# Experts taken in a ranked, spread order, and five weight pieces loaded earlier

**Profiler page.** One profiled execution on the slowest core, in us unless ns is written; L12 is line 12 of the kernel. 1 busy time (PEld: TensorE's weight loads), 2 busy tenths in 40 slices (PEclk: granted clock), 3 DMA queues, 4 the chain that ended last, 5 costly groups with the idle time before them and its releaser, 6 DMA issues.

```text
span 1250.6 us, 28017 instructions
## 1 busy us (share of the span) xinstructions
PE 997.6 (80%) x10675; PEld 492.7 (39%) x10676; DVE 472.3 (38%) x1212; ACT 165.3 (13%) x286; POOL 12.1 (1%) x39
## 2 busy tenths in 40 slices
PE   3899999988986775658979999998566699667775
PEld 1667777763341231212424443353122144322332
DVE  1886887885231221112323333333111142212223
ACT  2221223041110000001001111201000010101011
POOL 1100000000000000000000000000000000000000
PEclk9899999998997798878989999999778899978999
DMA  9987875799999999999999999569999999999996
GB/s 345 378 290 248 288 246 196 224 406 423 425 425 426 424 426 426 425 424 426 400 379 427 426 395 427 236 247 425 424 426 427 424 427 424 424 426 426 424 424 264
DMA packets 73053, 474.43 MB, mean 379 GB/s; under 512 B 7528, under 2 KB 9512, under 8 KB 39052
## 3 DMA queue, kind: packets, MB, share of 16 engines
q1 hardware_dynamic: 69904, 469.39, 91.6%
q10 hardware_dynamic: 2588, 3.03, 0.9%
q0 software_dynamic: 480, 0.83, 0.3%
HBM read 472.17 MB, written 1.06 MB: 378 GB/s over the span
## 4 chain that ended last, share of the span: by engine, by line
PE 48%; DMA 24%; SPq 15%; DVE 7%; issue 4%; ACT 1%; DVEq 0%; ACTq 0%
PE bank L1850 18%; PE acc L1478 11%; DMA gate_up<-in_w_gate_up_dram 10%; PE bank L1880 9%; SPq L404 9%; DMA down<-in_w_gate_up_dram 8%; SPq L416 4%; DMA gate_up<-in_w_ada_dram 3%; DMA gate_up<-in_w_down_dram 3%; PE bank L1788 3%; PE acc L1801 2%; DVE mod L1375 1%; PE bank L1500 1%; DVE mod L1400 1%; SPq L393 1%
## 5 line engine op out<-in xcount | busy, mean ns | idle before, releaser
L1850 PE MATMUL bank<-gate_up,mod 128*32 128x512 f32 x2128 | 289.6, 675 | 115.7 <-DMA gate_up<-in_w_gate_up_dram 90.9
L1850 PEld LDWEIGHTS bank<-gate_up,mod 128*32 128x32 f32 x2128 | 68.1, 118 | 291.9 <-issue 162.7
L1880 PE MATMUL bank<-gate_up,mod 128*32 128x256 f32 x2272 | 134.9, 382 | 39.2 <-DVE mod L1391 24.0
L1372 DVE STREAM_TRANSPOSE front<-bank 128x256 f32<-128x256 f32 x50 | 22.5, 450 | 360.1 <-PE bank L1850 360.1
L1478 PE MATMUL acc<-gate_up_r 128*128 128x512 f32 (+1 forms) x544 | 133.9, 392 | 4.8 <-DVE gate_up_r L838 3.1
L810 ACT ACTIVATE front<-front 128x256 f32<-128x256 f32 x50 | 20.8, 417 | 846.6 <-DVE front L1377 846.6
L1850 PE MATMUL bank<-down,mod 128*32 128x512 f32 x768 | 100.1, 646 | 28.4 <-DMA down<-in_w_gate_up_dram 23.5
L1478 PEld LDWEIGHTS acc<-gate_up_r 128*128 128x128 f32 x544 | 99.5, 190 | 31.0 <-issue 5.7
L1880 PEld LDWEIGHTS bank<-gate_up,mod 128*32 128x32 f32 x2272 | 69.8, 110 | 99.2 <-issue 26.2
L1340 DVE TENSOR_SCALAR front<-front 128x2 f32 (+1 forms) x101 | 22.7, 224 | 137.4 <-issue 137.4
L373 DVE TENSOR_TENSOR gate_up_r<-gate_up,gate_up_r 128x4096 fp32r<-128x4096 f32 (+1 forms) x18 | 73.2, 4069 | 0.6
(11 more groups left out here) (317 smaller groups left out, 759.2 us busy)
## 6 DMA issues: line engine op xcount, KB each, us to landing
gate_up<-in_w_gate_up_dram SPq DMA_DIRECT2D x87, 2048.0 KB, 38.6
gate_up<-in_w_down_dram SPq DMA_DIRECT2D x96, 1024.0 KB, 32.0
down<-in_w_gate_up_dram SPq DMA_DIRECT2D x21, 2048.0 KB, 33.8
gate_up<-in_w_ada_dram SPq DMA_DIRECT2D x12, 2048.0 KB, 13.3
x_room<-in_w_gate_up_dram SPq DMA_DIRECT2D x12, 2048.0 KB, 37.3
down<-in_w_down_dram SPq DMA_DIRECT2D x22, 1024.0 KB, 35.6
gate_up<-in_w_in_dram SPq DMA_DIRECT2D x9, 2048.0 KB, 9.1
gate_up<-in_w_gate_up_dram SPq DMA_DIRECT2D x12, 1024.0 KB, 9.6
```

The lines of the kernel that those rows point to most:

```text
L1372: dve.transpose(g_cap, chunk_cols(banks[4][:, 0:HW])).then_inc(ev("g_turned"), 1)
L1850: last = pe.matmul(banks[4][q * BM:(q + 1) * BM, :], xT[:, k * BM:(k + 1) * BM], w.rearrange("p a (i q n) -> p q a i n", q=NG, n=2 * BM)[: ...
L1880: last = pe.matmul(banks[7][q * BM:(q + 1) * BM, 0:HW], hidT[:, k * BM:(k + 1) * BM], in_groups(w[:, k % 2, :])[:, q], start=(k == 0), sto ...
```

**Starting point.**

- median of 3 runs: 1254.56 us (1253.42 to 1256.02)
- the profiled execution: 1252.33 us, span 1250.6 us
- TensorE busy: 997.6 us (80%)
- VectorE busy: 472.3 us (38%)
- DMA moved: 474.43 MB, mean 379 GB/s
- expert blocks: 50 (the results of the second layer are taken 50 times)
- first product of the first expert: at 296.41 us
- mean granted clock of TensorE: 0.927

**Task.**

```python
h2 = rms_norm(x, g_norm2) * (1.0 + sc2) + sh2
logits = h2 @ w_router + b_router
top_v, top_e = lax.top_k(logits, 4)          # 4 of 32 experts for each position
gate = softmax(top_v)
# for each expert e, on the positions that chose it:
gu = xblk @ w_gate_up[e] + b_gate_up[e]      # 1024 x 2048
g = minimum(gu[:, :1024], 7.0); u = clip(gu[:, 1024:], -7.0, 7.0)
hid = g * sigmoid(1.702 * g) * (u + 1.0)
y = hid @ w_down[e] + b_down[e]              # 1024 x 1024
x = x + gt2 * (sum over the four experts of gate * y)
out = rms_norm(x, g_final)
```

**Patch.** Experts 0 and 1 stay first. The other 30 are ranked by their number of blocks, larger first: keys are compared all with all, and a product with ones counts how many are larger. Rank r gets place 11 r - 10, taken back by multiples of 30 into the places from 2 on, so that consecutive ranks lie 11 places apart and the smallest is last. Products with comparison matrices then give first blocks and tables by place, and blocks are now numbered in that order, which drops one table read. Pieces 6, 7 and 16, 15, and 21 are loaded within the dense stage; to make room, the router's constants, `quarter_ident` and some activations live elsewhere, and the products `ada11` and their rows move from the end of the dense stage to between the attention steps. `start_acc` (the x products into the accumulator) moves too, and piece 17 goes later.

```diff
-    z_order += [f"out{j}t{t}" for j in range(2) for t in range(TILES)] + ["part11", "am11"]
-    r_order = ["logit_parts", "logits", "rank", "counts", "starts", "etab"]
+    z_order += [f"out{j}t{t}" for j in range(2) for t in range(TILES)]
+    r_order = ["logit_parts", "logits", "rank", "counts", "ranks", "starts", "not_used", "tables"]
...
-        yaT, ybT, mT, h2T = as_T(v_buf), as_T(q_buf), hT, hT
+        yaT, ybT = as_T(v_buf), as_T(q_buf)
+        mT = h2T = yaT
...
                     load_ada(j, f"ada{j - 1}")
+                if names[i] == "gb0":
+                    item_used(sp, "ada11")
+                    first_loads((6, 7))
+                if names[i] == "gb1":
+                    first_loads((16,))
+                if names[i] == "oa0":
+                    t_wait(sp, "o3")
+                    first_loads((15,))
+                    z_wait(sp, "am11")
+                    z_gone(sp, "gb1t1")
+                    first_loads((21,))
...
-            first_loads((17, 19, 4))
+            first_loads((19, 4))
...
-            item_used(sp, "ada11")
-            first_loads((6, 7))
             sp.wait_ge(ev("h2_ready"), 2 * TILES)
             first_loads((18,))
             z_wait(sp, "logit_parts")
-            first_loads((16,))
-            z_wait(sp, "logits")
-            first_loads((21,))
+            first_loads((17,))
             sp.wait_ge(ev("acc_set"), 1)
             first_loads((20,))
-            z_wait(sp, "etab")
-            first_loads((15,))
...
+            def key_of(cols, blocks):
+                return dve.scalar_tensor_tensor(key[:, cols], blocks, float(GMAX), bonus[:, cols], ALU.mult, ALU.add)
+            key_of(slice(E, E + 2), nbT[:, 0:2])
+            link(key_of(slice(0, E), nbB[0:E, :]))
+            dve.tensor_scalar(larger, key[:, 0:E], key[:, E:E + 1], None, ALU.is_lt).then_inc(ev("keys_ready"), 1)
...
-            def last_is_least():
...
+            def places():
+
+                bank = z_wait(dve, "ranks")
+                rank = bank[0:E, 0:E + 2]
+                dve.scalar_tensor_tensor(rough, rank, 11.0, shift, ALU.mult, ALU.add)
+                step = dve.tensor_scalar(place, rank, 11.0 / 30, -26.5 / 30, ALU.mult, ALU.add)
+                step.then_inc(z_free[z_use("ranks")[0]], 1)
+                z_gone(dve, "ranks")
+                link(dve.tensor_scalar(place, place, BIG, None, ALU.add))
+                link(dve.tensor_scalar(place, place, BIG, -30.0, ALU.subtract, ALU.mult))
+                link(dve.tensor_tensor(place, place, rough, ALU.add))
+                for dst, op in ((after, ALU.is_gt), (from_on, ALU.is_ge)):
+                    last = dve.tensor_scalar(dst, row_of.unsqueeze(1).to_broadcast([E, NQT, E]), col_of, None, op)
+                last.then_inc(ev("places_ready"), 1)
...
-            def places_of_blocks():
...
             attend(1)
+            ada(11)
             rows_times("gb1", 0, h_parts)
...
             attend(2)
+            late_rows(11)
...
             for t in range(TILES):
+                if t == 1:
+                    for name in z_order[-NZ:]:
+                        z_gone(pe, name)
+                    pe.wait_ge(ev("x2_ready"), TILES)
+                    start_acc(0)
+                    start_acc(1)
...
-                if t == 0:
-                    ada(11)
-            late_rows(11)
...
-            start_acc(0)
-            start_acc(1)
+            start_acc(2)
...
+            pe.wait_ge(ev("keys_ready"), 1)
+            bank = z_open("ranks")
+            pe.matmul(bank[0:E, 0:E], ones[0:E, 0:E], larger, start=True, stop=True, skip_group_check=True)
+            last = pe.matmul(bank[0:E, E:E + 2], larger, ones[0:E, 0:2], start=True, stop=True, skip_group_check=True)
+            z_put(last, "ranks")
...
+            pe.wait_ge(ev("columns_ready"), 1)
+            bank = z_open("tables")
+            pe.matmul(bank[0:E, 0:3 * E], ones[0:E, 0:E], by_place, start=True, stop=True, skip_group_check=True)
```

More of the change, by code:

```diff
@@ L50 @@
 EVENTS = ("acc_done", "acc_set", "ada_added", "ada_made", "angle_ready", "bias_part_ready", "bias_rest_ready",
-          "c_act_ready", "cmp_ready", "comb_done", "consts", "counters", "mul2_ready", "x2_half", "counts_ready", "crep_ready",
+          "c_act_ready", "keys_ready", "places_ready", "columns_ready", "comb_done", "consts", "counters", "mul2_ready", "x2_half",
+          "crep_ready",
           "down_used", "ex_ready", "exp_done", "g_ready", "gates_ready", "gt_done", "gT_ready",
@@ L197, in bass_hybrid_layer @@
         crep = room[:, 1536:1792].rearrange("p (k q) -> p k q", k=KC)
+        tri, ones = mod[:, 6, :], mod[:, 7, :]
+        wr = mod[:, 8:10, :].rearrange("p i (k e) -> p (i k) e", e=E)
         ident = sb("ident", [P, P])
-        quarter_ident = room[:, 1792:1824]
+        quarter_ident = front[:, 3072:3104]
         quarter_head = room[:, 1824:1856]
         def part(j):
-            if j == 11:
-                return bias_ring[:, 0, :]
             room = spare[:, 2048:3072] if j < 8 else h2[:, 1, :]
@@ L217, in bass_hybrid_layer @@
         iota_q = cut(BM)
-        iota_g = cut(GMAX)
-        slot_base = cut(GMAX)
-        block_hot = cut(GMAX)
+        slot_base = cut(GMAX + NG * 2)
+        block_hot = cut(GMAX + NG * 2)
         slots_gates = cut(4 * E).rearrange("p (e n) -> p e n", n=4)
@@ L238, in bass_hybrid_layer @@
         negtop, esum = cut(TILES), cut(TILES)
-        nbB, stB, enB = cut(E), cut(E), cut(E)
+        nbB, stB = cut(E), cut(E)
         nbT = cut(P)[0:E, :]
-        block_e, cmp = cut(GMAX), cut(GMAX)
-        key, least, moved, lasts = cut(E), cut(E), cut(E), cut(4 * E).rearrange("p (r e) -> p r e", r=4)
-        steps_at, one, few = cut(2 * GMAX).rearrange("p (r g) -> p r g", r=2), cut(1), cut(8)
+        iota_g = cut(GMAX + NG * 2)
+        numbers = cut(E)[0:E, :]
+        bonus, shift, key, rough, place = (cut(E + 2)[0:E, :] for _ in range(5))
+        larger = cut(E)[0:E, :]
+        after, from_on = (cut(P)[0:E, :].rearrange("p (q e) -> p q e", q=NQT) for _ in range(2))
+        by_place = cut(3 * E)[0:E, :]
+        blocks_by_place = cut(E)[0:1, :]
         logit_parts = cut(S)
         ncol = cut(4)
[L246 to L252, removed]
+        assert at[0] <= 3 * D
+        table = sb("table", [1, GMAX + 5 * E + 4], I32)
+        ORDER_AT = GMAX + 4 * E + 4
         GU_AT, DOWN_AT, TOTAL_AT = GMAX + 2 * E, GMAX + 3 * E, GMAX + 4 * E
@@ L274, in bass_hybrid_layer @@
         bs = late_col(H)
+        other_half = bs[:, 0:TILES]
         pos_f = col(TILES)
@@ L465, in load_bias, with first_loads @@
                                  dense[i][2].to_broadcast([P, cols])).then_inc(bias_in[i % 2], 16)
+            def first_loads(slots):
+                for slot in slots:
+                    first_load(sp, slot)
             item_used(sp, "ada1")
@@ L598, in _ @@
             pool.wait_ge(ev("w_upper_ready"), 8)
+            pool.dma_start(br, b_router[0:1, :].to_broadcast([P, E])).then_inc(route_in, 16)
+            pool.wait_ge(mod_stored, 16)
             pool.dma_start(wr, w_router[0].rearrange("(k p) e -> p k e", p=P)).then_inc(route_in, 16)
-            pool.dma_start(br, b_router[0:1, :].to_broadcast([P, E])).then_inc(route_in, 16)
+            pool.memset(tri, 1.0).then_inc(ev("pool_steps"), 1)
+            pool.memset(ones, 1.0).then_inc(ev("pool_steps"), 1)
+            pool.wait_ge(ev("pool_steps"), 4 + HALF)
+            pool.affine_select(out=tri, in_=tri, compare_op=ALU.is_gt, fill=0.0, base=0,
+                               pattern=[[1, P]], channel_multiplier=-1).then_inc(ev("route_consts"), 1)
+            pool.wait_ge(ev("merged_ready"), 4)
+            pool.tensor_tensor(quarter_ident, ident[:, 0:QR], ident[:, QR:2 * QR], ALU.add).then_inc(ev("route_consts"), 1)
+            for q in (2, 3):
+                pool.wait_ge(ev("route_consts"), q)
+                pool.tensor_tensor(quarter_ident, quarter_ident, ident[:, q * QR:(q + 1) * QR], ALU.add)\
+                    .then_inc(ev("route_consts"), 1)
             pool.wait_ge(ev("h2_ready"), 2 * TILES)
@@ L610, in _ @@
[L610 to L616, removed]
+            pool.iota(bonus[:, 0:E], pattern=[[-1, E]], base=0, channel_multiplier=0,
+                      allow_small_or_imprecise_dtypes=True).then_inc(ev("pool_steps"), 1)
@@ new lines, in _ @@
+            pool.iota(bonus[:, E:E + 2], pattern=[[0, 2]], base=0, channel_multiplier=-1,
+                      allow_small_or_imprecise_dtypes=True).then_inc(ev("pool_steps"), 1)
+            pool.memset(shift, -10.0).then_inc(ev("pool_steps"), 1)
+            pool.iota(numbers, pattern=[[0, E]], base=0, channel_multiplier=1,
+                      allow_small_or_imprecise_dtypes=True).then_inc(ev("counters"), 1)
+            for e in range(2):
+                pool.wait_ge(ev("pool_steps"), 7 + HALF + 4 * e)
+                for column, first in ((bonus, 2.0e6 - 1.0e6 * e), (shift, -30.0 - 10.0 * e)):
```

(136 more changed lines are left out.)

33 lines of the change are left out of this document (5 added, 28 removed).

**Predicted.** From slice 9 on the weight stream was taken to bound the kernel. 1254.6 us less 28 for spreading large experts and 5 for early pieces, 0 for the ranking, gave 1221.6 us; predicted 1221 us, range 1209 to 1237.

**Effect.** Change in run time: -1.7%.

The changed kernel takes 1233.11 us in the median (1232.2 to 1234.38) against 1254.0 us: a ratio of 0.983, 95% interval 0.981 to 0.984. That is 20.9 us less, where about 33 us were forecast; the time lies inside the forecast range. The profiled execution took 1232.2 us, its span is 1230.1 us (before 1250.6).

What follows compares the result with a forecast made beforehand.

Steps and rivals of the forecast that it cites:

- stops of it, 34.7 us in all: Expert stage: the weight stream falls short in slices 19, 20, 23, 25 and 26, by 34.7 us of transfer.
- what a lone five-block expert still costs: Expert stage, experts spread: about 62 us of computing against 54 us of ring lead leaves 4 to 8 us; 28 us off.
- one of four blocks fits: Expert stage: a lone expert of four blocks fits within the ring's lead of about 54 us.
- The early pieces and the start: Dense stage: five pieces loaded in slices 5 to 7, 12.3 us of transfer, of which 5 us count as saved.
- the moved products: Ranking chain before the experts: the x products leave it, counted together with the new ranking as 0 us.
- The forecast pause of a full ring: Before the first expert: ring full before TensorE starts at 296 us, refills wait; only 5 of 12 us count.
- The ranking for nothing: Before the experts: the ranking replaces one serial chain by another and x products leave it, 0 us.
- The way to the other side: Dense stage to experts: delayed output projections, experts about 10 us later, stall nearly as before; 1258 us, slower 0.04.

**Why the prediction was right in direction and too large in size.**

**What bounds the kernel, and the main cause.** The prediction said that the weight stream bounds the expert stage and that stops of it, 34.7 us in all, come where large experts stand close together. That was right. (A stretch lacks the transfer that it would have needed to reach 426 GB/s, the rate of the full slices.) The main cause of the 20.9 us is the order of the experts: with everything else of the change kept and only the old order put back, the kernel took 1250.7 us against 1233.1 us, so the order is worth 17.6 us, give or take 1 us, as the kernel before took 1255.0 us beside the one and 1254.0 us beside the other. With the old order the stretch from 780 to 850 us moved 261 GB/s, as before the change; spread, the slices of the expert stage lack 16.0 us in place of 34.7. The same experts ranked but side by side took 1311.3 us. The Trainium skill, page "Perfetto Trace Analysis", section "Optimization Strategy", says that where the most contended engine changes over time, interleaving the regimes may help; the trace agrees: a five-block expert keeps TensorE busy for 65 us, a single-block one has about 14 us of work (8.8 us in the first layer and 5.3 in the second) against 12 pieces x 2.46 = 29.5 us of loading, and mixing the two at equal bytes and equal blocks gave those 17.6 us. Between 860 and 905 us of the changed kernel, where experts of one block run, TensorE is busy for 26.59 of 45 us, at a granted clock of 0.73, and the stream is full:

```profile
860.00:905.00 45.00, 26.59 (x236) 7.65 (x240) 5.95 (x21) 1.70 (x2) 0.00 (x0) 0.73 1.01 427
```

**The step that was mis-sized most: what a lone five-block expert still costs.** The weights pass through a ring of 22 rooms of 1 MB, a piece each. For the largest expert, of five blocks, the prediction set 62 us of computing after its last gate-up piece against 22 x 2.46 = 54 us of ring, kept 4 to 8 us of stall and took off 28 us. Measured, that expert still costs 14.9 us between 650 and 700 us, and the order gave 17.6 us. Both sides of the comparison were off. The expert computes for 65 us after that piece, not 62, as the sum had left out what the first block still does with it (628.87 to 632.31 us). And the ring let in less than 22 pieces: 65 us less 14.9 is 50 us of transfer, between 20 and 21 pieces. A window of the changed kernel:

```profile
628.87:690.00 61.13, 57.16 (x796) 26.02 (x800) 22.45 (x77) 8.50 (x10) 0.00 (x0) 1.00 0.85 354
```

From 685 to 690 us nothing moves, so the 22 rooms behind that last gate-up piece are full; yet since it landed only 354 x 61.13 = 21.6 MB have moved, 20.6 pieces. So 1.4 of the 22 had been moved before it landed, as transfers overlap. This is worked out from the trace, no run tried it. With that expert held to four blocks, its other rows left out, the same stretch lacked 1.5 us and the kernel took 1222.2 us. So "one of four blocks fits" was right.

**The early pieces and the start: 5 us forecast, 4.3 us measured, by a wrong account.** The prediction took 5 of 12.3 us for the five pieces, since the ring would be full before the first expert, and 0 us for the moved products. The rest of the change with the old order measured 4.3 us, so the sum held, by luck: two misses, of 4.0 and 4.7 us, cancelled. The five pieces alone are worth more, 9.0 us: with them loaded late, the kernel took 1242.1 us. The forecast pause of a full ring is there (369 and 159 GB/s from 295 to 305 us) and costs 4 us. The other 5 or so (9.0 - 4.3 = 4.7 us) are spent elsewhere in the change, in a step that the prediction had put at nothing. The traces show two things there, neither tried by itself.

The first is piece 17, early before and late now, 2.46 us of transfer; the diff shows it, and the prediction did not count it. The second is `ada11`. Before, it ran in gaps in which TensorE waited for VectorE. The kernel before, TensorE in order of time (idle before each in brackets):

```profile
273.06 1.32 PE L1734 MATMUL bank<-ident,h 128*128 128x128 f32 x8 [1.41 <-DVE h L1203]
274.31 1.92 PE L1500 MATMUL acc<-gate_up,x_room 128*32 128x512 f32 x16
277.92 1.32 PE L1734 MATMUL bank<-ident,h 128*128 128x128 f32 x8 [1.69 <-DVE h L1203]
279.17 0.66 PE L1511 MATMUL acc<-x_room 128*32 128x128 f32 x8
```

Now it stands in the full dense stage. The chain that ended last, of the kernel before and then of the changed one (`ada11` is L1513, its rows are L1524):

```profile
183.96 1.01 PE bank L1665 x8
184.97 5.71 PE acc L1478 x24
```

```profile
184.35 1.01 PE bank L1678 x8
185.37 1.85 PE acc L1513 x16
187.22 5.67 PE acc L1491 x24
...
201.53 0.36 PE acc L1524 x8
```

These 2.2 us are on the chain of the changed kernel; on the chain of the kernel before the same products are not. From there on the whole dense stage of the changed kernel is later. Its end:

```profile
275.87 1.32 PE L1755 MATMUL bank<-ident,h 128*128 128x128 f32 x8 [0.36 <-DVE h L1224]
...
280.72 1.32 PE L1755 MATMUL bank<-ident,h 128*128 128x128 f32 x8 [0.82 <-DVE h L1224]
...
299.42 6.17 PE L1870 MATMUL bank<-gate_up,mod 128*32 128x512 f32 x40 [1.54 <-issue]
```

The last transposes of `h` come 2.8 us later (280.72 against 277.92 us), and with the dense stage come the rooms that the last pieces wait for. Most of the loss is there before those transposes: with piece 17 gone and the next rooms not yet free, the stream thins out from 260 to 270 us, by some 3.8 us of transfer. Windows of the kernel before and then of the changed one:

```profile
260.00:265.00 5.00, 5.00 (x24) 4.14 (x23) 4.93 (x7) 3.29 (x4) 0.00 (x0) 1.00 1.01 411
265.00:270.00 5.00, 5.00 (x24) 4.14 (x23) 4.56 (x7) 3.91 (x7) 0.00 (x0) 1.00 1.02 424
```

```profile
260.00:265.00 5.00, 5.00 (x24) 4.14 (x23) 4.52 (x6) 0.74 (x1) 0.00 (x0) 1.00 0.54 216
265.00:270.00 5.00, 5.00 (x24) 4.14 (x23) 4.92 (x7) 4.60 (x8) 0.00 (x0) 1.00 0.87 313
```

**The ranking for nothing: about right, with the clock in it.** The prediction put the longer ranking at 0 us, one serial chain for another. From those transposes to the first expert product it took 18.5 us before (277.92 to 296.41) and 18.7 us after (280.72 to 299.42). So the exchange cost nothing that counts in these two executions. But the same new chain took 16.7 us in the kernel with the five pieces loaded late (280.62 to 297.32) and 22.1 us, with a little more work on VectorE, in the kernel with at most four blocks for each expert (280.61 to 302.71). The granted clock differed between them, as the last section shows.

**The way to the other side.** The prediction's slower case was a full ring, a first expert 10 us later and a stall as before. The first expert starts 3.0 us later, with a pause of 4 us, and the stall is 15 us where the same stretch lacked 27 us before. The signs were right and all too weak to turn the result.

**What to carry to other kernels.**

When a stream through a ring bounds a stage and its consumers differ in length, compute for each long one the time from its last input to the release of its rooms, and compare it with what the ring really lets in after that input, here 20.6 pieces and not 22. Consumers below that cost next to nothing when they stand apart (1 to 2 us each here) and a great deal when they stand together (1233 us against 1311 us for the same work); one above it keeps a stop even when it stands alone (15 us here). Bytes moved ahead are worth what lead they leave where the stream becomes the bound, so count also the transfers that the same change delays, and whether a product that is moved leaves a gap or a full stretch.

**What the runs showed of the hardware.**

The granted clock fell to 0.50, 1.2 GHz, at the end of the router's chain, when TensorE did short products between waits. Shortly before, from 275 to 285 us, TensorE was busy for 6.8 of 10 us in the changed kernel and in the one with the pieces loaded late alike. The stretch of the lower clock and its depth still differed between kernels that issue nearly the same instructions there. Windows of the changed kernel, then of the one with the five pieces loaded late, then of the one with at most four blocks for each expert, with its first expert product from the timeline of TensorE:

```profile
285.00:290.00 5.00, 4.23 (x33) 2.17 (x32) 3.77 (x24) 1.17 (x3) 0.00 (x0) 0.92 1.00 423
290.00:295.00 5.00, 3.94 (x29) 1.86 (x25) 3.28 (x21) 0.38 (x1) 0.00 (x0) 0.50 1.02 429
```

```profile
290.00:295.00 5.00, 2.76 (x28) 1.61 (x28) 4.18 (x26) 0.38 (x1) 0.00 (x0) 1.00 1.01 421
295.00:300.00 5.00, 3.14 (x20) 1.02 (x24) 3.22 (x21) 1.28 (x1) 0.00 (x0) 0.69 1.01 416
```

```profile
285.00:305.00 20.00, 15.96 (x80) 8.60 (x84) 11.68 (x72) 3.56 (x6) 0.00 (x0) 0.50 0.75 306
...
302.71 3.64 PE L1871 MATMUL bank<-gate_up,mod 128*32 128x512 f32 x16 [1.70 <-issue]
```

The last transposes came within 0.2 us of each other in these three (280.72, 280.62 and 280.61 us), but the first expert product came at 299.42, 297.32 and 302.71 us. In a stage that the stream bounds and whose ring is full, such a delay is lost stream: the third kernel started its experts 3.3 us after the changed one, and at 320 us it had moved (310 - 306) x 320 = 1.3 MB less, 3.0 us of stream.
